# Layer 0 PEER experts: query sets, 96 u blocks and the gate grids in one pipeline

## What was changed

The first two stages become one, `peer_front`, in 96 slots after the query sets. Query sets and u blocks pass one ring of three blocks (`Blocks`). `Spread` lays four choices in 12 pieces each, 96 gate batches and 68 dots over the slots. In gate batches ACT does all of the weighing, and POOL none; DVE makes the low parts of all u blocks. One grid buffer serves all three grids; in the next stage its space (`yard`) holds the rings of `Turns` and `MixRows`. The choices of both layers look at 112 sums (4 x 16 and 12 x 4) and use bf16 digits. `peer_experts` has 128 turns, every fourth of them with a late u block, with 60 dots and all 128 mixes.

```diff
+    NARROW = 4
+    WIDE, FEW = NARROW * TOPK, (TOPK - NARROW) * NARROW
+    SUMS = WIDE + FEW
+    PIECES = 12
+
+    def __init__(self, nc, s, c, masked):
...
+        for rows, cols, to in ((slice(0, self.NARROW), slice(0, TOPK), slice(0, self.WIDE)),
+                               (slice(self.NARROW, TOPK), slice(0, self.NARROW), slice(self.WIDE, self.SUMS))):
+            shape = [P, N, rows.stop - rows.start, cols.stop]
+            last = v.tensor_tensor(cand[:, :, to].rearrange("p h (a b) -> p h a b", b=cols.stop),
+                                   v4[:, :, 0, rows].unsqueeze(3).broadcast_to(shape),
+                                   v4[:, :, 1, cols].unsqueeze(2).broadcast_to(shape), ALU.add)
...
+        by16, by4, low2, mid2 = (m[:, picked] for m in self.parts)
+        first, second = (m[:, picked] for m in self.digit)
+        v.tensor_scalar(by16, place, 4, None, ALU.logical_shift_right)
+        v.tensor_scalar(by4, place, 2, None, ALU.logical_shift_right)
+        v.tensor_scalar(low2, place, 3, None, ALU.bitwise_and)
+        link(v.tensor_scalar(mid2, place, 12, None, ALU.bitwise_and))
+        v.scalar_tensor_tensor(first, by4, float(self.WIDE // self.NARROW - self.NARROW), by16, ALU.subtract, ALU.max)
+        link(v.scalar_tensor_tensor(second, by16, float(self.NARROW), mid2, ALU.is_lt, ALU.mult))
+        link(v.tensor_tensor(second, second, low2, ALU.add))
+        yield
+        for side, digit in enumerate((first, second)):
+            link(v.tensor_tensor(hot3, digit.unsqueeze(2).broadcast_to(wide), self.steps16[:].unsqueeze(1).broadcast_to(wide), ALU.is_equal))
             link(v.tensor_tensor(hot4, hot4, n4[:, :, side].unsqueeze(2).broadcast_to(each), ALU.mult))
+            yield
             link(v.tensor_reduce(self.picks[:, 1 + side, picked], hot3, axis=AX.X, op=ALU.add))
...
-PAIRS = NKEYS // 2
-EARLY = PAIRS
-DOTS_EARLY = 36
+EARLY = 96
+LATE = NKEYS - EARLY
+TURN = NKEYS // LATE
+DOTS_EARLY = 68
+DOT_GROUP = 4
...
+class Blocks:
+    RING = 3
+    def __init__(self, nc, s, w_q, uT_tab, hTh, hTl):
+        self.nc, self.hTh, self.hTl, self.uT_tab = nc, hTh, hTl, uT_tab
+        self.w_v = w_q.rearrange("(k p) (s n) -> s p k n", p=P, n=P)
+        self.raw = [s.sb(f"block{i}", [P, KC, P]) for i in range(self.RING)]
+        self.high = [s.sb(f"block_h{i}", [P, KC, P], F32R) for i in range(self.RING)]
+        self.low = [s.sb(f"block_l{i}", [P, KC, P], F32R) for i in range(self.RING)]
+        self.bank = [s.ps(f"block_ps{i}", [P, SEQ]) for i in range(2)]
+        self.loaded = [s.sem(f"block_loaded{i}") for i in range(self.RING)]
+        self.high_ready, self.set_low, self.u_low, self.made, self.taken = (
+            s.sem(n) for n in ("block_high", "set_low", "u_low", "block_made", "block_taken"))
+        self.rows = lambda ap: ap.rearrange("p k n -> p (k n)")
+    def await_low(self, eng, r):
+        if r < SETS:
+            eng.wait_ge(self.set_low, r + 1)
+        else:
+            eng.wait_ge(self.u_low, r - SETS + 1)
+    def load(self, sp, r):
+        if r >= self.RING:
+            self.await_low(sp, r - self.RING)
+        raw = self.raw[r % self.RING][:]
+        if r < SETS:
+            sp.dma_start(raw, self.w_v[r]).then_inc(self.loaded[r % self.RING], 16)
+        else:
+            sp.dma_start(self.rows(raw), self.uT_tab[r - SETS]).then_inc(self.loaded[r % self.RING], 16)
+    def split_high(self, act, r):
+        act.wait_ge(self.loaded[r % self.RING], 16 * (r // self.RING + 1))
+        if r >= self.RING:
+            act.wait_ge(self.made, r - self.RING + 1)
+        self.nc.scalar.copy(self.rows(self.high[r % self.RING][:]), self.rows(self.raw[r % self.RING][:])).then_inc(self.high_ready, 1)
+    def split_set_low(self, pool, r):
+        pool.wait_ge(self.high_ready, r + 1)
+        at = r % self.RING
+        self.nc.gpsimd.tensor_tensor(self.rows(self.low[at][:]), self.rows(self.raw[at][:]), self.rows(self.high[at][:]).bitcast(F32),
+                                     ALU.subtract).then_inc(self.set_low, 1)
+    def split_u_low(self, dve, r):
+        dve.wait_ge(self.high_ready, r + 1)
+        at = r % self.RING
+        self.nc.vector.tensor_tensor(self.rows(self.low[at][:]), self.rows(self.raw[at][:]), self.rows(self.high[at][:]).bitcast(F32),
+                                     ALU.subtract).then_inc(self.u_low, 1)
+    def multiply(self, pe, r, cols):
+        self.await_low(pe, r)
+        if r >= 2:
+            pe.wait_ge(self.taken, r - 1)
+        high, low = self.high[r % self.RING], self.low[r % self.RING]
+        for k in range(KC):
+            for m, (w, x) in enumerate(((high, self.hTh), (high, self.hTl), (low, self.hTh))):
+                last = self.nc.tensor.matmul(self.bank[r % 2][:, 0:cols], w[:, k, :], x[:, k, 0:cols],
+                                             start=(k == 0 and m == 0), stop=(k == KC - 1 and m == 2))
+        last.then_inc(self.made, 1)
 
 
...
-    RING = 6
+    RING = 8
...
+class Turns:
+    RING_V, RING_G, RING_E = 4, 4, 4
...
+    def late(self, m):
+        return m % TURN == TURN - 1
+    def block(self, m):
+        return EARLY + m // TURN if self.late(m) else m - m // TURN
...
+def peer_front(...):
...
+    SCORES, BANKS, BATCH, SLOTS = 4, 5, 4, 3
+    BATCHES = GRID // BATCH
+    GATES_FROM, GATES_OVER = (18, 44, 70), 19
+    CHOICES = ((1, 8), (8, 16), (30, 42), (56, 68))
+    pieces = [Spread([(a, b, Picks.PIECES)]) for a, b in CHOICES]
+    exp_after = [piece.at[6] + 1 for piece in pieces]
+    turn_after = [b for a, b in CHOICES[1:]]
+    batches = Spread([(a, a + GATES_OVER, BATCHES) for a in GATES_FROM])
+    dot_slots = Spread([(17, 30, 13), (43, 56, 13), (69, 89, 28), (89, 95, 14)])
+    assert len(dot_slots.at) == DOTS_EARLY
+    SCALE_AT = 3
...
             @block.sync
+                for r in range(SETS + EARLY + blocks.RING):
+                    blocks.load(sp, r)
+
+                for b in range(2):
+                    sp.wait_ge(kept[b], 16 * (turns.RING_E // 2))
+                sp.wait_ge(stored, 16 * GRIDS)
+                for m in range(turns.RING_V):
+                    turns.load_turn(sp, m)
+                    turns.load_early(sp, m)
...
             @block.gpsimd
+                for n in range(SETS):
+                    blocks.split_set_low(pool, n)
+                pool.wait_ge(numbered, 1)
+                for i in range(DOTS_EARLY + dots.RING):
+                    dots.fetch(pool, i)
+                pool.wait_ge(stored, 16 * GRIDS)
+                for i in range(mixes.RING):
+                    mixes.fetch(pool, i)
...
             @block.tensor
+                for n in range(SETS):
+                    blocks.multiply(pe, n, SEQ)
+                    if n:
+                        score(n - 1)
                 for n in range(EARLY):
+                    blocks.multiply(pe, SETS + n, DENSE)
+                    if n == 0:
+                        score(SETS - 1)
+                    if n in turn_after:
+                        t = turn_after.index(n)
                         pe.wait_ge(pick.picked, t + 2)
                         if t:
                         for j in range(3):
                             last = nc.tensor.transpose(gps[:, j, :], pick.picks[:, j, :], c["ident"][:])
                         last.then_inc(turned, 1)
+                    for i in batches.inside(n):
+                        pe.wait_ge(second_hot, i + 1)
+                        pe.wait_ge(weighted, i + 1)
+                        if i >= BANKS:
+                            pe.wait_ge(filled, i - BANKS + 1)
+                        for m in range(BATCH):
+                            last = nc.tensor.matmul(bank[i % BANKS][:, m, :], second[i % SLOTS][:, m, :], first[i % SLOTS][:, m, :],
+                                                    start=True, stop=True)
+                        last.then_inc(spread, 1)
             @block.scalar
...
+                def weigh(i):
+                    act.wait_ge(first_hot, i + 1)
+                    for m in range(BATCH):
+                        t = i * BATCH + m
+                        last = nc.scalar.mul(first[i % SLOTS][:, m, :], hot[i % SLOTS][:, :, m], giT[:, 0, t:t + 1])
+                    last.then_inc(weighted, 1)
+                def gelu(n):
+                    act.wait_ge(blocks.made, SETS + n + 1)
                     if n >= 2:
                         act.wait_ge(kept[n % 2], 16 * (n // 2))
+                    nc.scalar.activation(gel[n % 2][:], blocks.bank[n % 2][:, 0:DENSE], ACT.Gelu).then_inc(blocks.taken, 1)
+                def keep(n):
+                    act.wait_ge(blocks.taken, SETS + n + 1)
+                    act.dma_start(early[n], gel[n % 2][:]).then_inc(kept[n % 2], 16)
+                def fill(i):
+                    g, b = i // BATCHES, i % BATCHES
+                    if b == 0 and g:
+                        act.wait_ge(stored, 16 * g)
+                    act.wait_ge(spread, i + 1)
```

(138 more changed lines are left out.)

593 lines of the change are left out of this document (176 added, 417 removed).

## The program it belongs to

```python
def peer(h, w_q, sub_keys, u_tab, v_tab):     # per layer; 8 heads, 128 keys, top 16, 16384 experts
    q = (xb @ w_q).reshape(tb, PEER_HEADS, 2, PEER_DHALF)
    sc = jnp.einsum('thpd,hpnd->thpn', q, sub_keys)
    top_s, top_i = lax.top_k(sc, PEER_TOPK)
    cand_s = top_s[:, :, 0, :, None] + top_s[:, :, 1, None, :]
    cand_id = top_i[:, :, 0, :, None] * PEER_NKEYS + top_i[:, :, 1, None, :]
    best_s, best_j = lax.top_k(cand_s.reshape(tb, PEER_HEADS, PEER_TOPK * PEER_TOPK), PEER_TOPK)
    ids = jnp.take_along_axis(cand_id.reshape(...), best_j, -1)
    gate = jax.nn.softmax(best_s, -1)
    hid = jnp.einsum('td,ted->te', xb, u_tab[ids])
    act = gate * jax.nn.gelu(hid, approximate=False)
    return jnp.einsum('te,ted->td', act, v_tab[ids])
```

## The kernel as it stood

| | us |
|---|---|
| median of three runs (lowest, highest) | 2547.35 (2540.91, 2608.12) |
| the profiled execution: its span, on the slowest core (core 6) | 2530.6 |
| spans of all cores | 2508.7 to 2530.6 |
| busy: PE, PEld, DVE | 2117.1, 1782.2, 1612.8 |
| busy: POOL, ACT | 896.2, 758.0 |
| one gate grid stored, issue to landing (3 stores, 8.4 MB each) | 24.4 |
| one early gelu stored, issue to landing (64 stores, 192 KB each) | 3.6 |

### Profiler output for the unedited kernel

How to read it: one execution, slowest core, us unless ns; L and a number is a source line. 1 busy time by engine, 2 the same in 40 slices (tenths; PEclk the granted TensorE clock), 3 DMA queues, 4 the chain that set the end, 5 groups by cost and what they waited for, 6 DMA issues and landing times. The chain is left out here.

```text
span 2530.6 us, 29167 instructions; the slowest of 8 cores (2508.7 to 2530.6 us)
## 1 busy us (share of the span) xinstructions
PE 2117.1 (84%) x10899; PEld 1782.2 (70%) x10899; DVE 1612.8 (64%) x3044; ACT 758.0 (30%) x1281; POOL 896.2 (35%) x548
## 2 busy tenths in 40 slices
PE   6998788876998788776399999998999994986685
PEld 5885688875888788655287878887888884556332
DVE  3532655533897478699277877877776665347864
ACT  2223233332223232344133333333333332310100
POOL 3340100032346777677233443434333320001350
PEclk9999899988999999999799999999999997975798
DMA  4320000032235657333699999999998764328896
GB/s 118 100 84 1 2 1 1 1 84 84 67 122 166 216 188 225 117 133 134 239 318 301 331 312 325 313 321 308 323 309 267 256 231 146 132 72 277 297 336 235
DMA packets 200875, 473.89 MB, mean 187 GB/s; under 512 B 16512, under 2 KB 122464, under 8 KB 191904
## 3 DMA queue, kind: packets, MB, share of 16 engines
q1 hardware_dynamic: 144720, 231.37, 28.5%
q0 software_dynamic: 46224, 201.87, 24.6%
q10 hardware_dynamic: 9792, 38.80, 4.1%
HBM read 431.88 MB, written 40.11 MB: 187 GB/s over the span
## 5 line engine op out<-in xcount | busy, mean ns | idle before, releaser
L2256 PE MATMUL p0e_ops<-p0e_vh,p0e_acth 128*128 128x512 f32 x768 | 244.2, 400 | 32.7 <-DVE p0e_actl L2366 28.1
L1830 POOL DMA_INDIRECT p0e_u_rows<-in_u_dram,p0h_ids x92 | 125.8, 1367 | 372.6 <-DVE p0e_u_rows L1837 328.9
L1854 POOL DMA_INDIRECT p0e_v_rows<-in_v_dram,p0h_ids x128 | 183.6, 1434 | 180.1 <-DVE trunk_h L1862 145.4
L2256 PE MATMUL p0e_ops<-p0e_vh,p0e_actl 128*128 128x512 f32 x768 | 241.2, 396 | 0.0
L2256 PE MATMUL p0e_ops<-p0e_vl,p0e_acth 128*128 128x512 f32 x768 | 241.0, 396 | 0.0
L2374 DVE TENSOR_TENSOR p0e_vl<-p0e_v,p0e_vh 128x1024 fp32r<-128x1024 f32 x128 | 156.4, 1222 | 94.8 <-ACT p0e_vh L2281 94.7
L1813 PE MATMUL p0s_qps<-p0h_hTh,p0s_high 128*128 128x384 f32 x512 | 179.8, 351 | 43.4 <-POOL p0s_low L1930 43.4
L1930 POOL TENSOR_TENSOR p0s_low<-p0s_raw,p0s_high 128x1024 fp32r<-128x1024 f32 x64 | 177.2, 2769 | 106.0 <-ACT p0s_high L2002 105.7
L1813 PE MATMUL p0e_hps<-p0h_hTh,p0e_uTh 128*128 128x384 f32 x512 | 174.3, 340 | 41.2 <-DVE p0e_uTl L2370 41.2
L2281 ACT CAST p0e_vh<-p0e_v 128x1024 fp32r<-128x1024 f32 x128 | 134.3, 1050 | 226.8 <-DMA p0e_v<-in_v_dram 145.7
L2256 PEld LDWEIGHTS p0e_ops<-p0e_vh,p0e_acth 128*128 128x128 f32 x768 | 145.4, 192 | 65.1 <-DVE p0e_vl L2374 37.0
(11 more groups left out here) (515 smaller groups left out, 4900.2 us busy)
## 6 DMA issues: line engine op xcount, KB each, us to landing
p0e_v<-in_v_dram SPq DMA_DIRECT2D x128, 512.0 KB, 12.6
p0s_raw<-in_uT_dram SPq DMA_DIRECT2D x64, 512.0 KB, 4.1
p0e_u<-in_uT_dram SPq DMA_DIRECT2D x64, 512.0 KB, 13.0
p0e_g<-gates SPq DMA_DIRECT2D x128, 192.0 KB, 12.8
gdnp_raw<-in_a_w_in_dram SPq DMA_DIRECT2D x16, 1024.0 KB, 5.8
early<-p0s_gel ACTq DMA_DIRECT2D x64, 192.0 KB, 3.6
p0e_ge<-early SPq DMA_DIRECT2D x64, 192.0 KB, 12.6
p0s_raw<-in_peer_w_q_dram SPq DMA_DIRECT2D x8, 1024.0 KB, 5.3
```

The costliest lines, as they stand in the source:

```text
L1830: self.nc.gpsimd.indirect_dma_start(self.rows[i % self.ring][:], None, self.u_tab, bass.IndirectOffsetOnAxis(ap=self.ids[:, at:at + 1], ax ...
L1854: self.nc.gpsimd.indirect_dma_start(self.rows[i % self.RING][:], None, self.v_tab, bass.IndirectOffsetOnAxis(ap=self.ids[:, i:i + 1], axis ...
L2256: last = nc.tensor.matmul(ops[t][half][:], lhsT[m % 4][:, at], rhs[m % VS][:, half * BANK:(half + 1) * BANK], start=(m == 0 and n == 0), s ...
```

## A guess before measuring

Experts were taken as bound by transfers (690 us), with TensorE close (675), and the front mainly by TensorE's work plus waits. Experts -130, front +36, ranking +5, narrower choices -8 sum to -97: 2450 us, range 2395 to 2515.

## On the chip

The edit saved 2.2% of the run time.

Four runs after the change have a median of 2490.36 us (2487.27 to 2490.75), beside 2548.22 us before: a ratio of 0.9778, with an interval from 0.976 to 0.9797. The kernel is 58 us faster. The profiled execution spans 2488.5 us on its slowest core (core 0), beside 2530.6 us. Some executions of any of these kernels fall into a slower state at a lower granted clock, so each time given here is a median over all runs, while each ratio compares fast runs alone, with runs of the kernel before made beside them, and it is the ratios that can be compared with each other.

The account below looks back on a forecast made before the run.

Parts of the forecast that it names:

- the front: Stretch from the last query set to the first mix: 508 us of TensorE work, waits and a gap, +36 us.
- Mixes and late u blocks ("experts"): Layer 0 experts' last stretch: 218 MB take 690 us, TensorE 675, so 845 us become about 715, -130 us.
- three waits of 15 us behind the grid stores: In the front: a gelu queued behind an 8.4 MB grid store waits about 15 us, three times.
- 20 us to the first mix: End of the front: a gap of some 20 us before the first mix, on top of 555 us.
- VectorE would add 5 us where the sets end: End of the query sets: ranking by VectorE (DVE) adds 5 us.
- Narrower choices would give 8 us in layer 1: Layer 1: narrower choices save 8 us.
- The way to the other side: Front: VectorE, ScalarE, TensorE wait in turn, 7.5 us a slot, 190 us more, about 2640 us; chance of slower 0.04.

## Review

### Why the prediction was right on the side and short on the front

The kernel fell from 2548.22 to 2490.36 us, a ratio of 0.9778. The prediction was 2450 us, in a range of 2395 to 2515, with 0.83 on faster by over 2%. The side and the range held. Of the forecast gain of 97 us only 58 came, because one term, the front's, was mis-sized.

**The main cause of the gain** is that 32 of TensorE's 64 late u blocks left the stretch of the mixes for a stretch in which TensorE had been waiting. The mixes shrank from 842.0 to 707.1 us, and the stretch from the first gelu to the first mix grew by 98.5, less than the 133 us of work that came into it (means over the cores; 24 matmuls a block, 0.173 us apart, some 4.2 us). With all but the first fetches of v rows cut out on either side, TensorE ran the mixes without a gap and needed 798.9 us before the change and 647.9 after. So its own work there fell by 151 us, 18 more than 32 such blocks, which no run explains; transfers cost it 43 us before and 59 after (51 by other runs of the same mixes), which leaves 135. The room in the front was this: before the change, the 64 early u blocks took 319 us for 266 us of TensorE's work, and then the gate matmuls waited for one-hots and for POOL's weighing of them. The waits list of the kernel before, core 0, from 1049 to 1254 us has (us in total, times, longest):

```profile
PE p0g_bank L2124 <- POOL p0g_first L2106: 44.7, 62, 6.6
```

Now blocks and gates fill each other's gaps: in the windows between the grid stores TensorE is idle for 6.5 of 186, 0.6 of 128 and 1.7 of 134 us.

**Mixes and late u blocks ("experts"), 845 to 715 us: right in size, with TensorE's part mis-sized.** The sum went by 218 MB at 316 GB/s (690 us) and by TensorE's 675 us, and added some for both being close. Measured were 707. But 675 was too high for TensorE's pace: it is 648. The transfers set the time, at a DMA share of 0.98 from 1400 to 1990 us. Both limits fell with the change: TensorE's from 799 to 648 us, and the bytes from 250 to 214 MB, by an estimate at 316 GB/s, the rate of the kernel before at a DMA share of 0.97, from 790 to 676 us. The 135 us needed both; with the transfers made light on either side, TensorE's work alone shows a gain of that size, but a run with less of its work and the old bytes was not made.

**Front, from 539 to 575 us: the step that failed.** The prediction summed 508 us of TensorE's work, three waits of 15 us behind the grid stores and 20 us to the first mix. The stretch from the first gelu grew by 98.5 us, from 526.0 to 624.5, where 36 were forecast; 13 of the difference are the starting value, which was read on one core and from the last set. The work was right: 507.5 us. The idle time, 118.5 us on core 0, was not:

- The three pauses behind the grid stores were foreseen, but took 19.3, 19.1 and 20.7 us of TensorE's time, 59 in place of 45. Their mechanism was also wrong in part. It was put down to the gelu stores standing in the same queue as the 8.4 MB store. With them on another queue ScalarE still waited up to 24.2 us and the first mix came only 6 us earlier. The store goes out in packets of 65 KB, and the queues took about equal numbers of them, so a queue of 4 KB packets moved 0.39 MB in 20 us while the store moved 7.34. The Trainium skill states this rule in "DMA: Bandwidth & Descriptors", section "Queues, rings and completion order": an engine takes its queues in turn and changes over only at the end of a packet. The trace agrees with it (112 packets beside 96 in those 20 us). But with all packets at 4 KB the stretch shrank by only 16 us in one burst, and by 15 in pieces over six slots. The pauses behind the first two stores fell to 9.8 and 9.5 us, and the third stayed at 21.0, at DMA shares of 0.97 to 1.00. That the rest comes with the bytes of the stores themselves (25 MB among the block loads and row fetches) fits this, and is not shown: a kernel without the stores was not run.
- The last five u blocks were not in the sum at all. 14 of the dots lay in these slots, each waited 3 to 5 us for its row in a ring of two, and VectorE made the next low part only behind them. TensorE was idle for 24.1 us. The pause from the last gelu to the first mix was 34.5 us, with TensorE idle for 26.4 of them on core 0, where 20 were forecast. With these 14 dots in earlier slots the last u blocks took 20 us less, the pause was 19.7 us, the stretch shrank by 35 us and the kernel took 2451.26 us, ratio 0.9638. Why the pause shrank with them is not shown: POOL fetches the first v rows only behind the last dots, and on every core the next stage began 12 to 15 us after the last of these fetches was issued; but with these fetches and the loads for the mixes held back until the gelus were stored, it began 21 us after the last fetch.
- Some 9 us more of idle time lay between the pauses.

That the kernel with the dots moved comes out at the forecast's 2450 us is chance. Its three pauses are still there, its front grew by 64 us where 36 were forecast, and its mixes shrank by 143 where 130 were.

**VectorE would add 5 us where the sets end:** missed, and small. On core 0 the sets begin at 610 us in both kernels, and the first gelu comes at 720.3 in place of 724.4 us; in the sets VectorE waits for scores as before (32.1 us beside 33.8) and isn't what bounds them. The other 4 of the 8 us in the mean over the cores arose ahead of the sets, where nothing was changed.

**Narrower choices would give 8 us in layer 1:** missed. Some operations became cheaper, but the stretch after the mixes stayed at 427.6 us (428.0 before). From the first to the last operation of its choices it fell from 114.2 to 111.4 us, and behind them it grew from 140.2 to 142.2 (means over the cores). The two views of `ownp_picks` (first before, core 6, then after, core 0) show one wait that grew; the lines are what ended the idle time before its operations (releaser: us, times):

```profile
  ACT ownp_picks L1644: 12.4, 2
```

```profile
  ACT ownp_picks L1655: 15.5, 2
```

VectorE waits for ScalarE's exponential 3 us longer than it did (11.1 and 13.9 us in the mean over the cores). Where the rest of the 8 us went is not shown.

**The way to the other side** was that VectorE, ScalarE and TensorE would wait in turn for each other, with 7.5 us for each slot of one u block and 2640 us for the kernel. It came true only in the last five u blocks, 47 us, and there through the dots. Between the pauses TensorE stayed busy, with VectorE at 156 of 186, 89 of 128 and 96 of 134 us.

### What to carry to other kernels

Add up the work of the bounding engine and then, by itself, the waits at the seams: what has to be issued, fetched or landed when a stage ends is easily left out of a sum of busy times, and here TensorE's idle time at the end of the front came out 30 us above the forecast, where the three stalls that were foreseen came out 14 above. Work that is fetched row by row through a ring of two belongs where the engine behind it has slack, and not in the last slots before a stage's end. When a limit is close to a second one, cut one of them out on both sides of the change: here the transfers held the mixes of both kernels 43 and 59 us above TensorE's pace, and TensorE's work fell by 151 us. That gives the size of one limit; whether the other would have held the gain back takes a run of its own.

### What the runs showed of the hardware

- 16 stores issued back to back by ScalarE, each of 128 packets of 4 KB, held its instruction stream for 18.7 us (17.4 and 15.0 at the other two grids); one store of 2,048 such packets held it for 0.38 us.
- TensorE's pace over the mixes, with all but eight v rows left out and so nothing to wait for (granted clock 1.00), was 648 us for 2,304 matmuls of 512 columns and 768 of 384.
- Loads of 192 KB in pieces of 512 bytes are not alike: with another order of the same pieces in DRAM, the mixes took 765 us in place of 699, and the DMA share from 1400 to 1990 us was 0.91, where the changed kernel has 0.98.
